# Attention trunk on 8 cores: queries and outputs of a 512-token block kept in the order of their residues of 16, and the last block of a head pair starts with its third pattern

### What does this kernel compute?

```python
D_MODEL, BATCH, SEQ, DEPTH, N_HEADS, HEAD_DIM = 1024, 8, 2048, 4, 16, 64
DILATED_PATTERNS = ((128, 1), (512, 4), (2048, 16))      # window, dilation

def dilated_pattern(q, k, v, slopes, window, dilation):
    # query t attends to keys t - j*dilation, j = 0..window//dilation, in blocks of 128 queries
    # against the block of keys before and its own
    ...
    s = jnp.einsum('bhrnqd,bhrnkd->bhrnqk', qb, kw) * (Dh ** -0.5)
    s = s - slopes[None, :, None, None, None, None] * (dist * dilation).astype(jnp.float32)
    s = jnp.where(valid[None, None, None], s, NEG_INF)
    ...
def dilated_attention(q, k, v):
    outs = [dilated_pattern(qh, kh, vh, slopes, w, d) for (w, d) in DILATED_PATTERNS]
    # the three outputs, weighted by their softmax denominators
    ...
def reference(x, ...):
    for layer in range(DEPTH):
        h = rmsnorm(x, g_norm[layer])
        proj = h @ w_in[layer]
        a_u, a_v, a_gate, q, k, v, b_gate, gate_logits = jnp.split(proj, splits, axis=-1)
        y_a = chunked_spatial_gating(gelu(a_u), gelu(a_v), ...) * silu(a_gate)
        y_b = dilated_attention(q, k, v) * silu(b_gate)
        g_a, g_b = jnp.split(jax.nn.sigmoid(gate_logits), 2, axis=-1)
        x = x + (g_a * (y_a @ w_proj_a[layer]) + g_b * (y_b @ w_proj_b[layer])) @ w_out[layer]
    return rmsnorm(x, g_final)
```

### Which lines change?

Queries are written in the order of their residues of 16 within their block of 512 (32 tokens of residue 0, then of residue 1, ...), and the bank of the outputs has the same order; the evacuation of the queries reads PSUM at a stride of 16 elements, and the normalisation writes back in the tokens' order. A piece of the first pattern is now 16 runs of 8 elements, one of the second 4 runs of 32, one of the third 32 in a row. Keys and values keep their layouts; the masks are written in the new order of the queries. In the last block of a pair the third pattern is the first of the five tasks (before: the third), and VL2 of the next pair is loaded ahead of VL1.

```diff
 def task(n, i):
     hp, b = n // 4, n % 4
-    kind = "s3" if i == 2 else "s12"
-    a = ((4, 6, 0, 0, 2) if b == 3 else (0, 2, 0, 4, 6))[i]
+    kind = "s3" if i == (0 if b == 3 else 2) else "s12"
+    a = ((0, 4, 6, 0, 2) if b == 3 else (0, 2, 0, 4, 6))[i]
...
+def queries_of(block, pat, u):
+
+    if pat == 0:
+        return block.rearrange("p (r j m) -> p j r m", r=16, j=4)[:, u, :, :]
+    if pat == 1:
+        return block.rearrange("p (k r m) -> p r k m", k=4, r=4)[:, u, :, :]
+    return block[:, u * 32:(u + 1) * 32]
...
-                    ins = mm(ps[bank + hh][:, cols], kt[r, k], qt[r, q], True, True)
+                    q = queries_of(qt[r, 512 * b:512 * (b + 1)], pat, u)
+                    out = ps[bank + hh][:, cols]
+                    if pat < 2:
+                        out = out.rearrange("p (a m) -> p a m", a=(16, 4)[pat])
+                    ins = mm(out, kt[r, k], q, True, True)
...
-                    return mm(ps[ob][:, ocols], vst, pt[:, hh, pcols], first, False)
+                    p = pt[:, hh, pcols]
+                    if pat < 2:
+                        p = p.rearrange("p (a m) -> p a m", a=(16, 4)[pat])
+                    return mm(queries_of(ps[ob], pat, u), vst, p, first, False)
...
-                    ins = act(m.MK[hp % 2][:, hh, pat, :], m.DIST, AF.Exp, -SLOPES[2 * hp + hh] * (1, 4)[pat])
+                    ins = act(m.MK[hp % 2][:, hh, pat, :].rearrange("p (c r m) -> p c r m", c=2, r=(16, 4)[pat]),
+                              m.DIST.rearrange("p (c m r) -> p c r m", c=2, r=(16, 4)[pat]), AF.Exp,
+                              -SLOPES[2 * hp + hh] * (1, 4)[pat])
...
-            eng.tensor_copy(out=dst[:, s * 512:(s + 1) * 512], in_=ps[bank][:, :]).then_inc(sem["evac"][bank], 1)
+                eng.tensor_copy(out=m.QT[hp % 2][:, s * 512:(s + 1) * 512].rearrange("p (r m) -> p r m", r=16),
+                                in_=ps[bank].rearrange("p (m r) -> p r m", r=16)).then_inc(sem["evac"][bank], 1)
...
-                tt(m.VY[r, hp, b * 512:(b + 1) * 512], ps[bank][r, :], m.DD[r, :],
+                tt(m.VY[r, hp, b * 512:(b + 1) * 512].rearrange("p (m r) -> p r m", r=16),
+                   ps[bank][r, :].rearrange("p (r m) -> p r m", r=16), m.DD[r, :].rearrange("p (r m) -> p r m", r=16),
                    ALU.mult).then_inc(sem["evac"][bank], 1)
...
             load_v0(hp)
+            load_v2(hp)
             load_v1(hp)
-            load_v2(hp)
```

More of the change, by code:

```diff
@@ L105, in pieces @@
         q = slice(j * 128, (j + 1) * 128)
-        out.append((0, q, slice((j - 1) * 128, j * 128) if j else None, q, j - 1, j, slice(jq * 128, jq * 128 + 128)))
+        out.append((0, jq, slice((j - 1) * 128, j * 128) if j else None, q, j - 1, j))
     for r in range(4):
         q = slice(512 * b + r, 512 * (b + 1), 4)
-        out.append((1, q, slice(512 * (b - 1) + r, 512 * b, 4) if b else None, q, 4 * r + b - 1, 4 * r + b,
-                    slice(r, 512, 4)))
-    return out
+        out.append((1, r, slice(512 * (b - 1) + r, 512 * b, 4) if b else None, q, 4 * r + b - 1, 4 * r + b))
+    return out
+def queries_of(block, pat, u):
[4 more added lines that the diff above has]
+    return block[:, u * 32:(u + 1) * 32]
 def weight_chunks(d):
@@ L273, in scores, with both @@
             qt, kt = m.QT[hp % 2], m.KT[hp % 2]
-            def both(cols, k, q):
+            def both(cols, k, pat, u):
                 for hh in range(2):
                     r = slice(hh * 64, hh * 64 + 64)
-                    ins = mm(ps[bank + hh][:, cols], kt[r, k], qt[r, q], True, True)
+                    q = queries_of(qt[r, 512 * b:512 * (b + 1)], pat, u)
[3 more added lines that the diff above has]
+                    ins = mm(out, kt[r, k], q, True, True)
                 return ins
@@ L282, in scores @@
                 for u in range(2):
-                    pat, q, kprev, kcur, _, _, _ = pieces(b)[a + u]
+                    pat, nq, kprev, kcur, _, _ = pieces(b)[a + u]
                     if kprev is not None:
-                        both(slice(u * 256, u * 256 + 128), kprev, q)
-                    ins = both(slice(u * 256 + 128, u * 256 + 256), kcur, q)
+                        both(slice(u * 256, u * 256 + 128), kprev, pat, nq)
+                    ins = both(slice(u * 256 + 128, u * 256 + 256), kcur, pat, nq)
             else:
                 for r in range(16):
-                    ins = both(slice(r * 32, (r + 1) * 32), slice(r, S, 16), slice(512 * b + r, 512 * (b + 1), 16))
+                    ins = both(slice(r * 32, (r + 1) * 32), slice(r, S, 16), 2, r)
             end(("s", l, t), ins)
@@ L311, in values, with pv @@
                     begin(key, ob)
-                def pv(vbuf, tile, pcols, ocols):
+                def pv(vbuf, tile, pcols, pat, u):
                     first = key not in opened
@@ L316, in pv @@
                     vst = vbuf[:, tile, 0:128] if hh == 0 else vbuf[:, tile, 64:192]
-                    return mm(ps[ob][:, ocols], vst, pt[:, hh, pcols], first, False)
+                    p = pt[:, hh, pcols]
+                    if pat < 2:
+                        p = p.rearrange("p (a m) -> p a m", a=(16, 4)[pat])
+                    return mm(queries_of(ps[ob], pat, u), vst, p, first, False)
                 if kind == "s12":
                     for u in range(2):
-                        pat, q, kprev, kcur, tprev, tcur, ocols = pieces(b)[a + u]
+                        pat, nq, kprev, kcur, tprev, tcur = pieces(b)[a + u]
                         vbuf = m.VL1 if pat else m.VL0[hp % 2]
                         if kprev is not None:
-                            pv(vbuf, tprev, slice(u * 256, u * 256 + 128), ocols)
-                        ins = pv(vbuf, tcur, slice(u * 256 + 128, u * 256 + 256), ocols)
+                            pv(vbuf, tprev, slice(u * 256, u * 256 + 128), pat, nq)
+                        ins = pv(vbuf, tcur, slice(u * 256 + 128, u * 256 + 256), pat, nq)
                 else:
                     for r in range(16):
-                        ins = pv(m.VL2, r, slice(r * 32, (r + 1) * 32), slice(r, 512, 16))
+                        ins = pv(m.VL2, r, slice(r * 32, (r + 1) * 32), 2, r)
                 end(("pv", l, t, hh), ins)
@@ L796, in qk @@
             bank = result(("qk", l, hp, w, s))
-            dst = (m.QT if w == 0 else m.KT)[hp % 2]
-            eng.tensor_copy(out=dst[:, s * 512:(s + 1) * 512], in_=ps[bank][:, :]).then_inc(sem["evac"][bank], 1)
+            if w == 0:
+                eng.tensor_copy(out=m.QT[hp % 2][:, s * 512:(s + 1) * 512].rearrange("p (r m) -> p r m", r=16),
+                                in_=ps[bank].rearrange("p (m r) -> p r m", r=16)).then_inc(sem["evac"][bank], 1)
+            else:
+                eng.tensor_copy(out=m.KT[hp % 2][:, s * 512:(s + 1) * 512], in_=ps[bank]).then_inc(sem["evac"][bank], 1)
         for ii in range(8):
@@ L812, in mask @@
             if kind == "s12":
-                mk = m.MK[hp % 2][:, :, pieces(b)[a][0], :].rearrange("p h (o c) -> p h o c", o=1).broadcast_to([128, 2, 2, 256])
+                mk = m.MK[hp % 2][:, :, a // 4, :].rearrange("p h (o c) -> p h o c", o=1).broadcast_to([128, 2, 2, 256])
                 p = m.PT[t % 4].rearrange("p h (a c) -> p h a c", a=2)
```

### Where does the old version spend its time?

The page is one execution under the profiler, slowest core; times in us unless marked ns, Lnnn a source line. Parts: engine busy times, 40 slices in busy tenths (PEclk is TensorE's granted clock), DMA queues, the critical chain, the costliest instruction groups (busy, mean ns, idle before and its releaser), DMA issues.

```text
span 3940.2 us, 80742 instructions; the slowest of 8 cores (3911.1 to 3940.2 us)
## 1 busy us (share of the span) xinstructions
PE 3722.6 (94%) x31168; PEld 2217.0 (56%) x31168; DVE 1715.1 (44%) x2713; ACT 1680.7 (43%) x2573; POOL 184.3 (5%) x216
## 2 busy tenths in 40 slices
PE   5898899999989989999989998999999998999997
PEld 4666645644656664654466665474446666546444
DVE  3355522443545542254345553244343555224435
ACT  3366632521246662432225665252122666415213
POOL 0000000000000000000000000000010000000000
PEclk8999999999999989999999998999999999999999
DMA  5433223223452222322443322222254233232224
GB/s 136 93 74 82 53 33 43 36 29 49 80 111 61 61 63 35 41 33 33 59 105 75 76 61 52 36 38 33 33 66 117 61 75 73 33 43 34 33 33 118
DMA packets 443456, 236.16 MB, mean 60 GB/s; under 512 B 204624, under 2 KB 438480, under 8 KB 443088
## 3 DMA queue, kind: packets, MB, share of 16 engines
q0 software_dynamic: 216448, 109.07, 21.8%
q1 hardware_dynamic: 226640, 121.93, 10.8%
HBM read 306.48 MB, written 33.55 MB: 86 GB/s over the span
## 4 chain that ended last, share of the span: by engine, by line
PE 89%; DMA 7%; DVE 1%; ACT 1%; issue 1%; POOL 0%; SPq 0%; DVEq 0%; ACTq 0%; POOLq 0%
PE ps L170 88%; DMA arena<-vd 5%; DMA arena<-w_in 2%; ACT arena L508 1%; DVE arena L749 1%; PE ps L229 1%; DVE arena L724 0%; DMA arena<-x 0%; PE ps L502 0%; DMA out<-arena 0%; PE ps L402 0%; POOL arena L979 0%; DVE arena L896 0%; DVE arena L773 0%; SPq L984 0%
## 5 line engine op out<-in xcount | busy, mean ns | idle before, releaser
L170 PE MATMUL ps<-arena 128*128 128x512 bf16 (+5 forms) x30880 | 3675.9, 294 | 164.2 <-DMA arena<-vd 70.7
L170 PEld LDWEIGHTS ps<-arena 128*128 128x128 bf16 (+1 forms) x30880 | 2176.6, 111 | 1661.4 <-issue 407.6
L508 ACT ACTIVATE arena<-ps 128x512 bf16<-128x512 f32 (+3 forms) x1760 | 1300.8, 751 | 1987.8 <-PE ps L170 1924.1
L724 DVE TENSOR_TENSOR arena<-ps,arena 128x512 bf16<-128x512 f32 (+3 forms) x800 | 529.4, 673 | 938.4 <-PE ps L170 864.3
L724 DVE TENSOR_TENSOR arena<-arena 128x1024 bf16<-128x1024 bf16 (+2 forms) x1028 | 626.2, 622 | 439.6 <-ACT arena L508 420.7
L798 DVE CAST arena<-ps 128x512 bf16<-128x512 f32 x256 | 177.0, 692 | 523.0 <-PE ps L170 523.0
L508 ACT ACTIVATE arena<-arena 128x512 f32<-128x512 f32 (+4 forms) x528 | 263.5, 533 | 151.9 <-DVE arena L724 126.6
L979 POOL DMA_DIRECT2D arena<-w_in x144 | 126.2, 879 | 2482.6 <-PE ps L170 2378.1
L896 DVE SCALAR_TENSOR_TENSOR arena<-arena,ps 128x512 bf16<-128x512 bf16 x128 | 87.9, 687 | 67.3 <-ACT arena L508 67.3
L749 DVE SCALAR_TENSOR_TENSOR arena<-arena 128x512 bf16<-128x512 f32 (+1 forms) x160 | 107.6, 745 | 14.3 <-ACT arena L508 14.3
L767 DVE CAST arena<-ps 128x512 bf16<-128x512 f32 x64 | 43.8, 689 | 137.7 <-PE ps L170 137.7
(11 more groups left out here) (15 smaller groups left out, 84.0 us busy)
## 6 DMA issues: line engine op xcount, KB each, us to landing
arena<-w_in POOLq DMA_DIRECT2D x144, 512.0 KB, 7.3
arena<-vd SPq DMA_DIRECT2D x96, 768.0 KB, 9.8
vd<-arena SPq DMA_DIRECT2D x128, 192.0 KB, 2.0
arena<-w_o POOLq DMA_DIRECT2D x32, 512.0 KB, 5.7
arena<-x SPq DMA_DIRECT2D x16, 512.0 KB, 13.7
arena<-w_pb POOLq DMA_DIRECT2D x16, 512.0 KB, 5.6
arena<-w_pa POOLq DMA_DIRECT2D x16, 512.0 KB, 6.2
out<-arena SPq DMA_DIRECT2D x16, 512.0 KB, 6.4
```

What stands on the lines that cost most here:

```text
L170: return eng.matmul(out, lhsT=lhsT, rhs=rhs, start=start, stop=stop, skip_group_check=True)
L508: return eng.activation(out=out, in_=in_, func=func, scale=scale)
L724: return eng.tensor_tensor(out=out, in0=a, in1=b, op=op)
```

### What were the times without the change?

| | |
|---|---|
| median time | 3936.57 us |
| the profiled execution: time, span | 3941.72 us, 3940.2 us |
| span of all cores | 3911.1 to 3940.2 us |
| TensorE busy | 3722.6 us (94%) |
| weight loads (beside the matmuls) | 2217.0 us (56%) |
| VectorE busy | 1715.1 us (44%) |
| ScalarE busy | 1680.7 us (43%) |
| chain that ended last: TensorE, DMA | 89%, 7% |

### What was predicted before the run?

TensorE was taken to set the pace in the attention; 90 + 45 + 41 + 45 - 25 - 15 = 181 us saved gave a forecast of 3755 us, with a range of 3670 to 3840 us.

### Faster or slower?

Slower: a run takes 2.5% more time than it did.

The changed kernel takes 4036.57 us (median of 4 runs, 4032.95 to 4040.39), the kernel before 3938.33 us in the same series; the ratio is 1.025 (95% interval 1.0232 to 1.0268). It is 98 us slower where 181 us less were forecast.

What follows compares the result with a forecast made beforehand.

Steps and rivals of the forecast that it cites:

- VectorE's and ScalarE's strided accesses are off the path: Strided reads and writes on VectorE and ScalarE: claimed not to set the time, with no cost in the sum.
- Second pattern, values, without the stride of its outputs: 1,792 value matmuls of the second pattern: 50 ns less each, at the first pattern's price, a gain of 90 us.
- Scores: 1,792 score matmuls of the second pattern: 25 ns less each without strided query reads, a gain of 45 us.
- Small matmuls of the third pattern: The third pattern's 8,192 small matmuls in the attention: an estimated 5 ns less each without the stride, 41 us gained.
- Runs of 8 in the first pattern: First pattern's matmuls, now in 16 runs of 8: a loss of about 25 us.
- The wait for the values' loads: TensorE waiting for values: the third pattern's earlier place in the last block frees VL2 earlier, regaining 45 of 70.7 us.
- New waits for ScalarE: TensorE in the attention: new waits for ScalarE, a loss of about 15 us.
- the way to the other side that was named: First pattern's runs of 8 cost a stride, losing 99 + 50 us; at worst about 3951 us; chance of slower 0.04.

### Why was the prediction wrong?

The prediction said that TensorE sets the pace in the attention, that its matmuls get cheaper without strides, and that the strided accesses of VectorE and ScalarE are off the path; it came to 3755 us.

The step that failed is "VectorE's and ScalarE's strided accesses are off the path": it stood there without a row or a reason, and VectorE's share was put at nothing. The main cause of the slowdown is the normalisation's write: on VectorE, to SBUF, at a stride of 16 bf16 elements, it took 2349 ns in place of 688 ns, 256 times. With that one instruction put back to operands in a row (which leaves the outputs in the order of the residues), and all the rest of the change in place, the kernel took 3777 to 3779 us. With the normalisation alone writing at that stride (and reading at 64 bytes) in the kernel before, it took 4120 to 4122 us, 187 us more than without. VectorE as a whole was only 44% busy before, but that says nothing of the slack at this place: in each block the two normalisations stand ahead of the keys' evacuation in VectorE's fixed order, and the keys leave the only PSUM bank that projections have. 2 x 1.66 = 3.3 us more ahead of it was more than the slack there, and TensorE waited 180.5 us for the keys' bank, in 104 waits of 1.7 us on average. The clock fell too: after one stretch of 2 us in which TensorE did next to nothing, it had about half its clock for 3.5 us, though after another as long it kept the full clock. Its mean granted clock on the slowest core went from 0.969 to 0.948, and was 0.963 with the normalisation put back.

That accesses to SBUF at a stride can be dear is stated in the Trainium skill, "SBUF — State Buffer", section "Door 1: The DMA port swizzle": lines of 16 bytes, a penalty for each access that goes to a new one, strides of up to 8 bf16 elements free. The traces agree for the write: at 32 bytes the normalisation took 2349 ns against 688 ns. In the changed kernel with the write in a row and the two reads at 128 bytes instead, it took 1035 ns and the kernel 3784 to 3803 us, so here the write was by far the dearer.

The other terms, from the kernel with only the normalisation put back against the kernel before:

- Second pattern, values, without the stride of its outputs: forecast 90 us; the busy time of the 128x128 matmuls fell from 421.6 to 330.6 us, 91 us. Scores: forecast 45 us; 255.8 to 201.9 us, 54 us.
- Small matmuls of the third pattern: forecast 41 us; 160.0 to 149.9 and 154.7 to 124.1 us, together 41 us. The forecast was 5 ns less for each; the scores gained 2.5 ns each and the values 7.5, so that only the sum was right.
- Runs of 8 in the first pattern: forecast a loss of 25 us; none is seen. The first pattern's values took 220 ns each before and 219 ns after at full clock, its scores 219 ns before and 219 ns after. So the way to the other side that was named, runs of 8 at the price of a stride, did not happen either.
- The wait for the values' loads: forecast 45 of 70.7 us taken back. With the new order alone it fell to 38.3 us; with the whole change but the normalisation it was 66.1 us, so that 4.6 us of the term were left. Shorter blocks that leave the loads less time would fit this, but that was not tested.
- New waits for ScalarE: forecast 15 us; 26.7 to 32.3 us, under 6.

These terms add up to 185 us in favour of the change, close to the 181 forecast, which is in part luck: the loads' term was 40 us too high, and the runs of 8, the scores and ScalarE's waits came out 43 us better than forecast. The two spans differ by 163 us (3940.2 to 3777.5): TensorE's busy time as a whole fell by 176.1 us, less than the groups' sum, and 10.4 us of waiting for the queries' evacuation are new. The time with the normalisation put back is inside the range of 3670 to 3840 us: TensorE's part held, and one unpriced VectorE instruction turned the sign. On the matmuls' outputs, the Trainium skill, "PSUM — Partial Sum Buffer", section "Specifications (TRN2)", says that any non-contiguous access slows matmuls significantly. Here a stride of 4 fp32 elements did (312 against 220 ns) and runs of 8 did not (219 ns), so the measurement narrows it. What stays open is what inside VectorE or SBUF makes the strided write dear; only its price and that it is the write were shown.

### What carries over to other kernels?

A layout that takes strides away from one engine can hand them to another, as here: price each instruction that converts between the layouts by itself, for reads and writes apart. Where a conversion can't be avoided, let it read at the stride and write in a row: with that the whole change took 3784 to 3803 us in place of 4037 (the kernel before: 3933), with the outputs in the tokens' order. And an engine's share of busy time doesn't say that it has slack: look at what stands behind the longer instruction in its program order, and who waits for that.

### What did the runs show of the hardware?

- VectorE, 64x512, fp32 from PSUM and SBUF to bf16 in SBUF: all in a row 688 ns, reads at a stride of 128 bytes 1035 ns, write at a stride of 32 bytes 2349 ns, and 2354 ns with reads at 64 bytes as well. A copy 128x512 from PSUM at a stride of 64 bytes took 692 ns, as in a row.
- ScalarE's masks, which now read fp32 from SBUF at strides of 16 and 64 bytes, went from 417 to 647 ns for 256 elements (mean of both). With the normalisation put back, TensorE's waits for ScalarE were 32.3 us against 26.7 before.
- TensorE, 128x128 at full clock: outputs at a stride of 16 bytes 312 ns, in runs of 8 fp32 elements 219 ns, in runs of 32 elements 220 ns, in a row 220 ns. Scores, 64x128: queries read at a stride of 8 bytes 291 ns, in runs of 8 elements 219 ns, in runs of 32 elements 217 ns, in a row 219 ns.
